# mLSTM heads of a hybrid decoder step: each head's new-state products go behind the next fill, in two row groups of 32 rows, and the new n moves to the samples' bank

## What was changed

Three things are changed.

`new_state(h)` is issued later: for the first three heads behind the fill of the next head's first step, ahead of that step's `numden`; for the last head where it stood. The last product of it, the new n, now goes to columns 64 to 71 of bank 4, behind the samples' numerators and denominators, and waits for `den_read` of its own head (DVE has read that bank).

The two products for C read different partitions: the first four sequences stand on partitions 0 to 31, the last four on partitions 32 to 63. For that `vb` becomes 64 partitions x 4 sequences x 128, made with a new constant `blkh`; `kws` and the samples' rows of `vtm` are held twice, the second time on partitions 32 to 63, by one more copy on POOL and one more on ACT in each layer. PE waits once for POOL's copy (`kws_copied`).

```diff
         def new_n(h):
 
-            b = 5 if h == MH - 1 else (h * (TT + 1) + TT) % 2
-            return ps[:, b, SEQ - P:SEQ - P + DECB]
+            return ps[:, 4, 2 * NS:2 * NS + DECB]
...
-                v = vtm[0:NS, TT, h * MD:(h + 1) * MD]
-                pool.tensor_tensor(vb[0:NS], bc(v.unsqueeze(1), [NS, DECB, MD]), bc(con("blk")[0:NS, :].unsqueeze(2), [NS, DECB, MD]),
-                                   ALU.mult).then_inc(vb_ready, 1)
+                v = vtm[0:2 * NS, TT, h * MD:(h + 1) * MD]
+                half = [2 * NS, DECB // 2, MD]
+                pool.tensor_tensor(vb[0:2 * NS, 0:DECB // 2, :], bc(v.unsqueeze(1), half),
+                                   bc(con("blkh")[0:2 * NS, :].unsqueeze(2), half), ALU.mult).then_inc(vb_ready, 1)
...
             read_out(layer, pool, ("aw", 0))
+            pool.tensor_copy(kws[NS:2 * NS, :], kws[0:NS, :]).then_inc(kws_copied, 1)
+            pool.wait_ge(kws_copied, since(layer, kws_copied, 1))
             pool.tensor_tensor(kwsum, kw[:, 0, :], kw[:, 1, :], ALU.add).then_inc(kw_summed, 1)
...
                 pe.wait_ge(bc_ready, since(layer, bc_ready, min(2 * h + 4, 2 * MH)))
+                pe.wait_ge(kws_copied, since(layer, kws_copied, 1))
                 k = kws[0:NS, h * MD:(h + 1) * MD]
                 for a in range(2):
-                    pe.matmul(ps[:, 6 + a, :], k, vb[0:NS, 4 * a:4 * a + 4, :], start=True, stop=True)
-                if h == MH - 1:
-                    pe.wait_ge(fill_free, since(layer, fill_free, len(FILLS)))
+                    rows = slice(a * NS, (a + 1) * NS)
+                    pe.matmul(ps[:, 6 + a, :], kws[rows, h * MD:(h + 1) * MD], vb[rows, 0:DECB // 2, :], start=True, stop=True)
+                pe.wait_ge(den_read, since(layer, den_read, h + 1))
                 mm = pe.matmul(new_n(h), k, con("blk")[0:NS, :], start=True, stop=True)
                 mm.then_inc(cs_done, 1)
...
                     fill(k)
                 if last:
                     spread(h + 1, 1)
+                if j == 0 and h >= 1:
+                    new_state(h - 1)
                 numden(k)
-                if j == TT:
+                if k == NK - 1:
                     new_state(h)
...
                 ins = act.copy(vtm[0:rows, i, :], src)
+                if i == TT:
+                    ins = act.copy(vtm[rows:2 * rows, i, :], src)
...
+    put("blkh", np.concatenate([s[:, None] // DECT == np.arange(4 * a, 4 * a + 4)[None, :] for a in range(2)], 0))
```

More of the change, by code:

```diff
@@ L105 @@
                           ("cneg", TT * NCP), ("c01", TT * NCP), ("sel4", MH * P), ("m32", NS), ("blk", DECB), ("hsum", MH * MH),
-                          ("nneg", 2 * NS), ("kneg", 2 * P), ("tsel", 2 * P), ("rowm", NH), ("fng", KC)])
+                          ("nneg", 2 * NS), ("kneg", 2 * P), ("tsel", 2 * P), ("rowm", NH), ("blkh", DECB // 2), ("fng", KC)])
 MIX, MIX_W = columns([("upad", 4 * UW), ("cT", 4 * N), ("ctmp", 2 * N), ("qm", MH * N), ("km", MH * N),
@@ L145 @@
              "pn_ready": 1, "sq_ready": 16, "sq_used": 14, "h_ready": 8, "conv_ready": 4, "c_ready": 4, "ln_ready": 1,
-             "rows_ready": 1, "wexp_ready": 1, "bc_done": 8, "bc_ready": 8, "ms_done": 20, "gm_ready": 20, "e_ready": 20,
+             "rows_ready": 1, "kws_copied": 1, "wexp_ready": 1, "bc_done": 8, "bc_ready": 8, "ms_done": 20, "gm_ready": 20, "e_ready": 20,
              "st_ready": 20, "nd_done": 20, "head_fin": 4, "qi_ready": 4, "msq_ready": 4, "ha_ready": 4, "vb_ready": 4,
@@ L411, in build_step @@
         kw_summed = sem("kw_summed")
+        kws_copied = sem("kws_copied")
         pc_done = sem("pc_done")
```

## The computation

```python
S = jnp.einsum('bhtd,bhsd->bhts', qc, kc) * jnp.exp(logD)
num = jnp.einsum('bhts,bhse->bhte', S, vc) + inter[..., None] * jnp.einsum('bhtd,bhde->bhte', qc, C)
den = jnp.sum(S, axis=-1) + inter * jnp.einsum('bhtd,bhd->bht', qc, n)
h = num / jnp.maximum(jnp.abs(den), jnp.exp(-mt))[..., None]
...
C_new = decay[..., None, None] * C + jnp.einsum('bhs,bhsd,bhse->bhde', w, kc, vc)
n_new = decay[..., None] * n + jnp.einsum('bhs,bhsd->bhd', w, kc)
```

## Where the time went without the edit

| what | value |
|---|---|
| three timed runs | 2027.31, 2029.34, 2030.2 us (median 2029.34) |
| the profiled execution | 2030.93 us, of which the span is 2029.3 us |
| PE busy | 1953.7 us, 96% of the span |
| DVE, ACT, POOL busy | 49%, 33%, 6% |
| mean granted clock of TensorE | 0.965 of full speed |

### Profiler output for the unedited kernel

One profiled execution on the slowest core, in us unless ns is written; L12 is line 12 of the kernel. 1 busy time (PEld: TensorE's weight loads), 2 busy tenths in 40 slices (PEclk: granted clock), 3 DMA queues, 4 the chain that ended last, 5 costly groups with the idle time before them and its releaser, 6 DMA issues. The chain is left out here.

```text
span 2029.3 us, 34653 instructions
## 1 busy us (share of the span) xinstructions
PE 1953.7 (96%) x14490; PEld 1783.3 (88%) x14490; DVE 1001.7 (49%) x1728; ACT 679.6 (33%) x1323; POOL 116.8 (6%) x165
## 2 busy tenths in 40 slices
PE   8999979989999999999999999899899999999996
PEld 7777867768999999999987888686699999999996
DVE  7424665653455442444474256557444554424434
ACT  3523335663233221222234222457522422112221
POOL 0021221000000000000001122200000000000000
PEclk9989988998999999999999889799999999999998
DMA  6111353002322223222141123620033222222221
GB/s 236 52 35 65 105 171 132 32 22 79 109 96 84 94 84 103 89 84 93 63 161 42 42 79 99 223 76 22 29 103 113 84 93 84 87 91 84 94 84 45
DMA packets 48956, 180.88 MB, mean 89 GB/s; under 512 B 6714, under 2 KB 6746, under 8 KB 48226
## 3 DMA queue, kind: packets, MB, share of 16 engines
q1 hardware_dynamic: 40178, 142.71, 21.1%
q0 software_dynamic: 8624, 35.96, 5.6%
HBM read 165.82 MB, written 16.94 MB: 90 GB/s over the span
## 5 line engine op out<-in xcount | busy, mean ns | idle before, releaser
L857 PE MATMUL ps<-xh,late_w 128*128 128x272 f32 x3328 | 561.5, 290 | 1.8 <-ACT slab L1558 1.8
L1690 DVE TENSOR_TENSOR late_w<-ring,late_w 128x1024 fp32r<-128x1024 f32 x180 | 220.7, 1226 | 556.2 <-ACT late_w L1364 556.2
L857 PEld LDWEIGHTS ps<-xh,late_w 128*128 128x128 f32 x3328 | 473.9, 190 | 2.6 <-issue 2.3
L1364 ACT CAST late_w<-ring 128x1024 fp32r<-128x1024 f32 x180 | 188.5, 1047 | 637.5 <-PE ps L857 637.4
L857 PE MATMUL ps<-xl,late_w 128*128 128x272 f32 x1664 | 345.1, 289 | 0.0
L857 PEld LDWEIGHTS ps<-xl,late_w 128*128 128x128 f32 x1664 | 263.6, 190 | 0.0
L857 PE MATMUL ps<-ah,late_w 128*128 128x272 f32 x1408 | 234.7, 288 | 0.0
L857 PEld LDWEIGHTS ps<-ah,late_w 128*128 128x128 f32 x1408 | 198.8, 188 | 0.0
L857 PE MATMUL ps<-mh,late_w 128*128 128x272 f32 x576 | 98.4, 288 | 0.0
L1531 ACT ACTIVATE slab<-ps,stat 128x31 f32<-128x31 f32 (+5 forms) x204 | 84.2, 446 | 9.8 <-DVE stat L1965 4.7
L1044 PE MATMUL ps<-xh,fill_w 128*128 128x272 f32 x256 | 85.5, 334 | 0.8
(11 more groups left out here) (341 smaller groups left out, 3325.8 us busy)
## 6 DMA issues: line engine op xcount, KB each, us to landing
ring<-in_W SPq DMA_DIRECT2D x258, 512.0 KB, 3.4
slab<-in_pages POOLq DMA_DIRECT2D x64, 128.0 KB, 2.6
slab<-in_c POOLq DMA_DIRECT2D x8, 512.0 KB, 5.1
out_sC<-slab POOLq DMA_DIRECT2D x8, 512.0 KB, 3.0
slab<-in_win POOLq DMA_DIRECT2D x2, 2048.0 KB, 8.1
out_oldwin<-in_cwin POOLq DMA_DIRECT2D x2, 2016.0 KB, 14.6
xT<-in_xT SPq DMA_DIRECT2D x8, 272.0 KB, 5.5
xT<-in_xT POOLq DMA_DIRECT2D x8, 272.0 KB, 3.5
```

Of the source, the lines that this page charges most:

```text
L857: mm = pe.matmul(out[:, a, :], w[:, k * P:(k + 1) * P], x[:, a * NHALF:(a + 1) * NHALF], start=start, stop=stop)
L1364: act.copy(hi, ring[:, u % RING, 0:hi.shape[1]]).then_inc(wh_ready, 1)
L1690: dve.tensor_tensor(lo, ring[:, u % RING, 0:hi.shape[1]], hi.bitcast(F32), ALU.subtract).then_inc(wl_ready, 1)
```

## A guess before measuring

PE's issue and its clock were taken as the bound. Products for C −4.0, clock −10.2 and ACT's copy +1.0 made −13.2 us from 2030.93; forecast 2017, own range 2012 to 2023, overall range 2009 to 2026.

## Timing with the edit

The edit saved 0.65% of the run time.

The changed kernel takes 2018.9 us (median of five runs, 2010.55 to 2019.79); the kernel before, on the same chip, 2030.2 us (five runs, 2027.31 to 2032.21). The ratio is 0.9935, with a 95% interval of 0.9913 to 0.9957. The forecast was 2017, with a range of its own of 2012 to 2023.

What follows compares the result with a forecast made beforehand.

Steps and rivals of the forecast that it cites:

- The bound: In the first layer's heads, what PE issues and how fast is the time; other engines matter where PE waits.
- The products for C: New state of six heads: two row groups save 0.76 us, less 0.1 for the break; −4.0 us in all.
- The rival that 32-row groups don't run side by side: New-state products: the 4.0 us are lost and half of the clock's gain stays away; 2027, chance 7%.
- The waits: Heads 0 to 2: later new state, DVE's new C and `vb` stay hidden; no PE wait there or for `head_fin`.
- ACT's copy: Ahead of the copies of q and k: the second copy has no cover and adds +1.0 us for two layers.
- The clock: Ends of heads: one fall of 3.4 us each, 13.6 us a layer instead of 23.85; −10.2 us.
- the prediction's own sign: It would be wrong if the sum at half speed stayed above 20 us a layer.
- Head 3: Last head: new n waits for DVE's read of bank 4 and starts no earlier than now; gain 0.
- Later stages: Falls of the clock in later stages may become longer or shorter; 2 us allowed either way.
- the clock gives nothing back: Ends of heads: the 2.9 us narrow run brings the clock down as long as now; −3.0 us, 2028, chance 14%.
- the clock falls at two places: Each end of a head: falls of 6.8 and 3.4 us at two narrow places; +14 us, 2045, chance 4%.
- the clock stays up at most ends of heads: Half of the falls still counted vanish, another 6.8 us in all; 2010, chance 11%.

Runs made afterwards that it cites:

- Experiment 1: Kernel before with the move alone: new place, new bank and the wait for `den_read`, 32 rows, no copies; 2020.0 us, ratio 0.9952.
- Experiment 3: Changed kernel with the second copy of the samples' values made by POOL instead of ACT; 2015.9 us, ratio 0.9931.
- experiment 6: Changed kernel with the last head's new n back in bank 5, not waiting for `den_read`; 2016.3 us, ratio 0.9935 to the kernel before.
- experiment 8: The changed kernel run and profiled once more, unaltered; 2021.2 us, ratio 0.9955 to the kernel before.
- experiment 4: Changed kernel with half of the next fill (12 products) inside the samples' narrow products of heads 0 to 2; 2008.8 us, ratio 0.9896.
- experiment 10: Changed kernel with the samples' eight products with C issued twice, lengthening the narrow run; 2045.9 us, ratio 1.0075 to the kernel before.
- experiment 7: Changed kernel with experiments 3, 4 and 6 together, and 12 of the tail's first products inside head 3's narrow run; 1997.5 us, ratio 0.9839.
- 9: Experiment 7 with the move taken back: `new_state` right behind the samples' products, new n in the old banks; 2010.2 us, ratio 0.9903.

## Afterwards

### Why the prediction was right, step by step

- **The bound** held: what PE issues, and at which clock, made up the whole of the 12.0 us.
- **The products for C**: right, and sized too small. The forecast took 0.76 us by the earlier trace rows, less 0.1 for the break; the rows show 0.86, and no cost of a break that stands out: the heads' work is down by 2.8 and 2.9 us a layer, against 2.0 forecast. Experiment 1, without the groups, does show one, some 0.2 us a break. The rival that 32-row groups don't run side by side is out.
- **The waits**: right. PE has no new wait in heads 0 to 2, and none for `head_fin`: DVE's new C now runs from 144.61 to 145.82, and the scores that need it start at 150.76. `vb` takes 1.03 us in place of 1.89 and stays hidden.
- **ACT's copy**: +0.6 us a layer, 1.2 in place of 1.0. Experiment 3 takes it away.
- **The clock**: the mechanism is right, the term too large. It was to give back 10.2 us at the ends of heads and gave 5.1 (3.4 in the second profile). In heads 0 to 2 five of six falls have the 3.4 us that I took; the sixth and both of head 3 have 6.8. By the prediction's own sign, a sum above 20 us a layer, the second layer (20.4 us) came out on the wrong side, and the first (17.0) did not.
- **Head 3**: this is the step that failed. "0" was right of the start of the new n (1.87 us behind the first product for C, 1.82 before) and wrong of the clock, which was taken to fall for 3.4 us there as before. Its falls went to 6.8 us in both layers. In the kernel before they began 0.07 and 0.13 us ahead of the tail's first product, in the changed one 2.9 and 1.6 us ahead of it. In the second layer the wait for `den_read` has a part in that (0.54 us of idle PE); experiment 6 undoes the wait alone, and against experiment 8, where the clock falls at nearly the same place, the fall is 3.4 us in place of 6.8. In the first layer PE waits for nothing, since the clock had fallen ahead of the products for C. What sets the place of a fall in the run is open.
- **Later stages** gave 2.7 us more (attention −3.4, end +0.7), beyond the 2 us allowed. No part of the change touches them, and I have no experiment that tells why. This, and the work, make up for what the clock term lacks, so the total came closer to the forecast than its parts, which is luck.
- **The rivals.** That the clock gives nothing back is out by experiment 4, where it gives back most. The rule weighed beside it, that of the Trainium skill ("TensorE: Matmul & The Clock Gate", section "Why this matters for your kernels"), ties such drops to gaps in which PE is idle. It doesn't account for these places: the falls of experiment 10 came with PE busy for 6.81 of 6.81 and 10.22 of 10.22 us. That the clock falls at two places did not happen: no stretch at half speed begins at the island behind the fill. That the clock stays up at most ends of heads did not happen with this change (none of the eight kept full speed); experiment 4 brings it about for six of them.
- **What I had not asked** is how the two parts stand to each other. Each alone gives about what both give, since both shorten the same narrow run. What is left of it, the samples' own products, holds the clock down; once it is split, the move is worth 12.7 us (experiments 7 and 9).

Open: runs of one kernel spread by up to 13 us (2012.08 to 2024.97 in experiment 1, with mean clocks from 0.975 to 0.969; 2010.55 to 2019.79 for the changed one), and the stages ahead of the first head take 101.5 to 105.0 us from kernel to kernel, with nothing in the edits that explains it. Some profiles have falls near 104 and 111 us (the kernel before has both, of which the earlier trace rows shows the first) and others don't. Differences of under 5 us between these kernels rest on their rows, not on their times.

### What to carry to other kernels

Look for long runs of narrow products on a busy PE and read the granted clock behind them: tall products that are there anyway, put into the middle of such a run, cost under 1 us a layer here and brought most of the loss back. Price an edit by what it leaves of the whole run, not by what it takes out, since two edits that shorten the same run don't add up, and one may pay only after another. A wait behind such a run can cost twice, once as idle time and once through the clock, as experiments 6 and 8 show for one place.

### What the hardware showed beyond this

- Twelve tall products (1.5 us at full speed) inside the samples' narrow products took away all six falls of heads 0 to 2 (experiment 4), and with twelve of the tail's, and the bank of experiment 6, head 3 kept one of 3.4 us in two layers (experiment 7).
- The falls at the ends of heads had three lengths in all of these profiles, 3.4, 6.8 and 10.2 us, and went with how much of the narrow run was left when the clock fell (experiments 6 and 8). The length at one place differed between two profiles of the same kernel: the changed one has 3.4 us at head 1 of the first layer in one profile and 6.8 in the other.
- A pair of products on two groups of 32 rows goes about as fast as on two groups of 64: 0.96 us for four instructions of 512 columns, against 1.06 in the earlier trace rows to a next product of another kind.
